# Hybrid decoder layer on eight cores: a new order of work in the first tile

## Chip, cores and metric

The kernel runs on the eight NeuronCores of one Trainium2 chip. The batch of 32 sequences is split: each core handles four sequences of 2048 positions and 1024 channels, and no core speaks to another. The metric is the device time in microseconds of the slowest core, as the median of several runs.

## What is computed

```python
def reference(x, mem, ...):
    h = rmsnorm(x, g_pre)
    proj = h @ w_in                       # 1024 -> 2048: pool, ssm, q, and a gate for each
    y_pool = pool_mixer(u_pool, w_pool, pool_scale)   # causal mean over 2, 4, 8, 16, minus identity
    y_ssm = s5_mixer(u_ssm, ...)          # complex diagonal state space, scan over time, gelu, GLU
    y_att = memory_attention(q, mem, g_mem, w_kv)     # 4 heads of 64 into 256 memory tokens
    y = concat([y_pool, y_ssm, y_att]) * silu(gate)
    return x + rmsnorm(y @ w_out, g_post)
```

## The kernel before

A core cuts its four sequences into eight tiles of 1024 positions (`T`), tile n = 0 to 7. Every engine has one program, a list of calls written out by hand, and the engines meet in semaphores; an engine takes its instructions strictly in the listed order, so a call that waits holds back all that is listed behind it.

Tiles 1 to 7 run in a steady loop. Tile 0 has a program of its own, since the weights are prepared in it, between its own matmuls:

- **u blocks.** Eight row blocks of x are normed (`square` on ACT, `front_rstd` on POOL, `h_scale` on DVE, L866), transposed on PE (L1384), copied (L515), and multiplied with the 384 ssm columns (`u_block`, L1402). `u_copy` (DVE, L873) empties each result. PE's block p waits for the u copy of block p-2.
- **W1 tables.** `w1_tables` (DVE, six operations of 1536 columns, L823) build the state input matrix, `w1_transpose` (PE, fp32, L1682) turns it in three steps, `w1_copy` (ACT, L698) stores it. The bank pX is shared by these steps.
- **q chunks** (`q_chunk`, PE, L1425) and the turning of u (`u_transpose`, L1454).
- **Memory.** `memory_kv` (L1634, L1639) makes keys and values of the memory tokens in bank pX; `kT_copy` (ACT) and `V_copy` (DVE, L1038) take them out. `state_in(0, 0)` (PE, L1487) writes pX next and so waits for both.
- **Fold.** The pool map is folded into the pool columns of `w_in`: four times `fold_transposes` (PE, fp32, L1652), `fold_T_copy` (ACT, L688), `fold_matmul` (PE, fp32, L1671), two `fold_copy` (ACT, L693). The first pool chunk waits for the last `fold_copy`.
- **State space tables.** `cl_tables(half)` (DVE, six operations of 864 columns each, L823 and L1121), `k_matrix` (PE, L1698), `k_copy` (DVE, L1140 and L1143), `t_matrix` (PE, L1714), `t_copy` (ACT, L703). `k_matrix(0)` waits for both halves of `cl_tables` and for the third operation of `rotate_in(0, 0)` (DVE, L909 to L918), which needs `state_in(0, 0)` and the rotation tables (ACT, L676 to L679).
- **Attention.** Four units u, each with `scores(u, 0)` and `scores(u, 1)` (PE, L1532), two `score_exp` (ACT, L546), `values(u)` (PE, eight matmuls, L1554), `den_inverse` (ACT, an Ln and an Exp, L554 and L556) and `att_scale` (DVE, L989). All scores of tile 0 go through the bank pS and all exponentials into the one buffer PT. `values(u)` waits for `att_scale(u-1)`, as both use pX.
- **Gate chunks** (`gate_chunk`, PE, L1425) fill in between, and `gate_phase(0)` closes the tile: y out, gelu, gates 2 to 7. PE's gate chunk 2 stands behind `state_in(0, 2)` in the list and waits for the SiLU of gate chunk 0 on ACT.

The casts of the gate weights (`gate_cast`, ACT, L492) are spread through the fold, and the loads of gate weights 4 to 7 wait on the SP queue each for the cast that frees its buffer. POOL's loads of `w_glu` and `w_out` wait for `k_matrix(2)`, and its scaling of `wkv` stands behind them.

Of the kernel before, what the change touches and what calls it, by code (L numbers as in the profile page):

```python
# [59 lines left out]
def build_nc(NB, L):  # L60
# [24 lines left out]
    with contextlib.ExitStack() as es:  # L85
# [70 lines left out]
        SS = [Area(SA_t[:]), Area(SA_t[:]), SB]  # L156
        xl = Area(wi.base.bitcast(F32))
# [183 lines left out]
        def glu_bank(n, u):  # L341
            return pX if u % 2 == 0 else (pB if n + 1 < N else pS)

# [144 lines left out]
        def scalar_program(e):  # L488
# [49 lines left out]
            def score_exp(n, u, mc):  # L538
                e.wait_ge(smm.sem, smm.at(n, u, mc))
                if u > 0 and mc == 0:  # L540
                    e.wait_ge(pvmm.sem, pvmm.at(n, u - 1))
                elif u == 0 and mc == 0 and n > 0:
                    e.wait_ge(att_g.sem, att_g.at(n - 1, 1))
                    e.wait_ge(u_t[0].sem, u_t[0].at(n))
                    e.wait_ge(u_t[1].sem, u_t[1].at(n))
                e.activation(out=PT.v([[1, 1024]], off=1024 * mc), in_=pS.v(), func=AF.Exp).then_inc(pexp.sem, 1)  # L546
# [127 lines left out]
            def rotation_tables():  # L674
                e.wait_ge(turns.sem, 1)
                e.activation(out=cosT.v(), in_=sinT.v(), func=AF.Abs).then_inc(tables.sem, 1)  # L676
                e.wait_ge(tables.sem, 1)
                e.activation(out=sinT.v(), in_=sinT.v(), func=AF.Sin, scale=-TWO_PI).then_inc(tables.sem, 1)
                e.activation(out=cosT.v(), in_=cosT.v(), func=AF.Sin, scale=-TWO_PI,  # L679
                             bias=small.v([[1, 1]], off=21)).then_inc(tables.sem, 1)  # L680
# [50 lines left out]
            w1_copy(0)  # L731
            w1_copy(1)
            w1_copy(2)
            q_copy(0, 0)
            ug_copy(0)
            ug_copy(1)
            q_copy(0, 1)
            ug_copy(2)
            kT_copy(0)
            rotation_tables()  # L740
            decay_rows(0, 0)
            fold_T_copy(0)
            fold_T_copy(1)
            fold_copy(0)
            fold_copy(1)
            fold_T_copy(2)
            gate_cast(0)
            fold_copy(2)
            fold_copy(3)
            fold_T_copy(3)  # L750
            gate_cast(1)
            fold_copy(4)
            fold_copy(5)
            gate_cast(2)
            fold_copy(6)
            fold_copy(7)
            gate_cast(3)
# [14 lines left out]
            for u in range(4):  # L772
                score_exp(0, u, 0)
                score_exp(0, u, 1)
                if u == 1:
                    pool_copy(0, 2)
                den_inverse(0, u)
# [38 lines left out]
        def vector_program(e):  # L816
# [557 lines left out]
        def tensor_program(e):  # L1374
# [54 lines left out]
            def q_chunk(n, a):  # L1429
                if a == 0:  # L1430
                    if n > 0:
                        e.wait_ge(glu_m.sem, glu_m.at(n - 1, 5))
                    else:
                        e.wait_ge(q_cast.sem, q_cast.at(7))
                else:
                    e.wait_ge(um_cp.sem, um_cp.at(n, order(n)[7]))
                bank = pB if a == 0 else pA
                proj_half(n, bank, 384 + 128 * a, 0)
                if n == 0 and a == 0:
                    w1_transpose(1)  # L1440
                proj_half(n, bank, 384 + 128 * a, 1).then_inc(qmm.sem, 1)
# [76 lines left out]
            def scores(n, u, mc):  # L1518
                a, half = divmod(u, 2)
                if u == 0 and mc == 0:  # L1520
                    if n == 0:
                        e.wait_ge(t_cp.sem, t_cp.at(2))
                    else:
                        e.wait_ge(yg_cp.sem, yg_cp.at(n - 1, 2))
                    e.wait_ge(q_cp.sem, q_cp.at(n, 1))
                    if tiles[n][1] == 0:
                        e.wait_ge(kT_cp.sem, kT_cp.at(tiles[n][0]))
                        e.wait_ge(V_cp.sem, V_cp.at(tiles[n][0]))
                else:
                    e.wait_ge(pexp.sem, pexp.at(n, u - (1 - mc), 1 - mc))  # L1530
                for hh in range(2):
                    ins = e.matmul(pS.v([[1, 512]], off=512 * hh),  # L1532
                                   lhsT=kT.v([[1, 128]], off=a * 256 + mc * 128, p0=64 * hh, np_=64),
                                   rhs=qT.v([[1, 512]], off=a * 1024 + half * 512, p0=64 * hh, np_=64), start=True,
                                   stop=True)
                ins.then_inc(smm.sem, 1)

            def values(n, u):
# [11 lines left out]
                for mc in range(2):  # L1550
                    for part in range(2):
                        for hh in range(2):
                            w = ones.v() if part else Vv.v([[1, 64]], off=mc * 256 + a * 128 + 64 * hh)
                            ins = e.matmul(pX.v([[1, 512]], off=512 * part, p0=64 * hh, np_=64), lhsT=w,  # L1554
                                           rhs=PT.v([[1, 512]], off=(mc * 2 + hh) * 512), start=mc == 0,
                                           stop=mc == 1)
# [16 lines left out]
            def gate_chunk(n, k, h=None):  # L1573
# [45 lines left out]
            def memory_kv(b):  # L1619
                mT = mem_area(b)  # L1620
                if b == 0:
# [10 lines left out]
                for a in range(2):  # L1632
                    for dc in range(8):
                        ins = e.matmul(pX.v([[1, 256]], off=256 * a), lhsT=wkv.v([[1, 128]], off=dc * 512 + a * 128),  # L1634
                                       rhs=mT.v([[1, 256]], off=dc * 256), start=dc == 0, stop=dc == 7)
                ins.then_inc(kvmm.sem, 1)
                for mc in range(2):
                    for dc in range(8):
                        ins = e.matmul(pX.v([[1, 256]], off=512 + 256 * mc),  # L1639
                                       lhsT=mT.v([[1, 128]], off=dc * 256 + mc * 128),  # L1640
                                       rhs=wkv.v([[1, 256]], off=dc * 512 + 256), start=dc == 0, stop=dc == 7)
                ins.then_inc(kvmm.sem, 1)
# [103 lines left out]
            pool_chunk(0, 0, 1)  # L1746
            k_matrix(0)
            pool_chunk(0, 1, 0)
# [3 lines left out]
            pool_chunk(0, 1, 1)  # L1752
# [11 lines left out]
            scores(0, 1, 1)  # L1764
            values(0, 1)
            scores(0, 2, 0)
            gate_chunk(0, 1, 0)
            scores(0, 2, 1)
            values(0, 2)
            scores(0, 3, 0)  # L1770
            gate_chunk(0, 1, 1)
            scores(0, 3, 1)
            values(0, 3)

            def gate_phase(n):
                y_out(n, 0)
                if n > 0:
                    gate_chunk(n, 0)
                y_out(n, 1)
                if n > 0:  # L1780
                    gate_chunk(n, 1)
                y_transpose(n, 0)
# [151 lines left out]
```

## Time and profile before

| | us |
|---|---|
| median of three runs (964.5 to 967.62) | 965.08 |
| the profiled execution | 961.03 |
| its span, slowest core (core 1) | 959.5 |
| spans of the eight cores | 951.5 to 959.5 |
| granted TensorE clock, mean of each core | 0.980 to 0.985 |

The profile is of one execution, core 1 where nothing else is said. Times are from the span's start. A granted clock of 1.00 is 2.4 GHz and 0.50 is 1.2 GHz. An "idle before" in a row is the time in which the engine stood still ahead of it, with the engine and line that ended the wait. An fp32 matmul counts twice in the trace, a transpose once: one `fold_matmul` is x16, one `k_matrix` x32, one `fold_transposes` or `w1_transpose` x8.

### The profile page before, as it was taken

The numbers are of one execution on the slowest core, as the hardware profiler recorded it, in microseconds if no ns is written. First come the engines' busy times: TensorE is split into PE (matmuls) and PEld (weight loads), VectorE is DVE, ScalarE is ACT, GpSimd is POOL, SyncE is SP. The second block draws the span as 40 slices with busy tenths as digits, with TensorE's granted clock in tenths as the row PEclk, the third lists the DMA queues.
The fourth block names the chain that finished last, engine by engine and source line by source line (L and its number), as shares of the span: only waits on it lengthen the run. The fifth ranks groups of instructions, "written<-read, shape, count | busy, mean of one in ns | idle before, by whom it ended". The sixth has DMA issues, their size and how long they took to land.

```text
span 959.5 us, 16671 instructions; the slowest of 8 cores (951.5 to 959.5 us)
## 1 busy us (share of the span) xinstructions
PE 904.2 (94%) x5520; PEld 447.2 (47%) x5520; DVE 674.6 (70%) x791; ACT 625.9 (65%) x911; POOL 182.8 (19%) x227
## 2 busy tenths in 40 slices
PE   1878959899999999999999999999999999999996
PEld 0566424444554445544555444544555444544542
DVE  4873639677777569667777569657878568667857
ACT  5666477557964688467863687367863787267754
POOL 1500601402122120312122110312031120301030
PEclk9997899999999999999999999999999999999999
DMA  8935704729865596529954596629855695229354
GB/s 240 252 72 162 119 9 99 166 61 200 216 149 124 117 243 157 119 49 214 230 136 99 131 257 138 124 54 231 202 129 100 146 253 139 45 39 221 92 176 176
DMA packets 124596, 141.24 MB, mean 147 GB/s; under 512 B 91808, under 2 KB 96608, under 8 KB 124512
## 3 DMA queue, kind: packets, MB, share of 16 engines
q1 hardware_dynamic: 113568, 107.01, 41.8%
q0 software_dynamic: 10800, 33.10, 20.3%
q8 instruction: 46, 0.75, 0.3%
q14 instruction: 38, 0.31, 0.1%
q10 hardware_dynamic: 144, 0.07, 0.0%
HBM read 88.57 MB, written 33.55 MB: 127 GB/s over the span
## 4 chain that ended last, share of the span: by engine, by line
PE 85%; DMA 6%; ACT 3%; DVE 2%; issue 2%; SPq 1%; POOL 1%; ACTq 0%; DVEq 0%; POOLq 0%
PE ps_all L1425 35%; PE ps_all L1612 22%; PE ps_all L1402 8%; PE ps_all L1418 7%; PE ps_all L1554 3%; DMA wkv<-w_kv 2%; PE ps_all L1532 2%; DMA csT<-x 2%; PE ps_all L1487 1%; PE ps_all L1512 1%; DMA out<-slot_a 1%; PE ps_all L1505 1%; PE ps_all L1671 1%; PE ps_all L1463 1%; PE ps_all L1714 1%
## 5 line engine op out<-in xcount | busy, mean ns | idle before, releaser
L1612 PE MATMUL ps_all<-late,Gt 128*128 128x512 bf16 x1024 | 231.5, 380 | 0.0
L1425 PE MATMUL ps_all<-slot_a,wi 128*128 128x512 bf16 x832 | 190.1, 385 | 1.6 <-ACT wi L693 1.3
L1425 PE MATMUL ps_all<-late,wi 128*128 128x512 bf16 x832 | 184.3, 379 | 0.2 <-DVE slot_a L972 0.2
L1612 PEld LDWEIGHTS ps_all<-late,Gt 128*128 128x128 bf16 x1024 | 95.6, 98 | 124.5 <-issue 17.1
L1425 PEld LDWEIGHTS ps_all<-slot_a,wi 128*128 128x128 bf16 x832 | 79.9, 99 | 97.5 <-issue 8.3
L1425 PEld LDWEIGHTS ps_all<-late,wi 128*128 128x128 bf16 x832 | 79.6, 98 | 94.3 <-issue 0.3
L1294 POOL TENSOR_TENSOR st_in<-st_in,small 128x1 f32<-128x1 f32 x72 | 53.1, 737 | 278.4 <-ACT junk L510 278.3
L564 ACT ACTIVATE junk<-ps_all 128x1024 bf16<-128x1024 f32 x64 | 65.5, 1024 | 56.4 <-PE ps_all L1612 54.7
L1301 POOL TENSOR_TENSOR Gt<-late,Gt 128x512 bf16<-128x512 f32 x48 | 57.1, 1190 | 120.5 <-DVE late L881 120.4
L972 DVE SCALAR_TENSOR_TENSOR late<-ps_all,st_out,gpost 128x1024 f32<-128x1024 f32 x40 | 51.2, 1281 | 39.8 <-ACT st_out L573 36.7
L510 ACT ACTIVATE junk<-xn 128x1025 bf16<-128x1025 f32 x67 | 70.8, 1056 | 12.8 <-DMA xn<-x 12.3
L1418 PE MATMUL ps_all<-Ug,wg 128*128 128x512 bf16 x288 | 71.1, 384 | 2.5 <-ACT Ug L583 2.5
L621 ACT ACTIVATE Gt<-ps_all 128x1024 bf16<-128x1024 f32 x48 | 48.9, 1022 | 34.0 <-PE ps_all L1425 33.9
L881 DVE SCALAR_TENSOR_TENSOR late<-late,ps_all 128x512 f32<-128x512 f32 x48 | 32.9, 685 | 51.4 <-ACT late L524 46.0
L546 ACT ACTIVATE PY<-ps_all 128x1024 bf16<-128x1024 f32 x64 | 64.6, 1010 | 2.6 <-PE ps_all L1532 2.5
L866 DVE TENSOR_SCALAR hb<-xn,st_in 128x1024 bf16<-128x1024 f32 x67 | 60.5, 903 | 6.1 <-POOL st_in L1294 6.0
L524 ACT ACTIVATE late<-ps_all 128x512 f32<-128x512 f32 x48 | 28.6, 595 | 54.4 <-PE ps_all L1418 54.1
L947 DVE TENSOR_TENSOR late<-late,csT 128x1032 f32<-128x1032 f32 x48 | 59.0, 1229 | 4.2 <-DVE late L925 2.6
L925 DVE TENSOR_TENSOR_SCAN late<-late 128x516 f32<-128x516 f32 x48 | 57.8, 1245 | 3.1 <-DVE late L918 1.9
L972 DVE SCALAR_TENSOR_TENSOR slot_a<-ps_all,st_out,gpost 128x1024 f32<-128x1024 f32 x24 | 30.8, 1282 | 33.0 <-ACT st_out L573 27.3
L600 ACT ACTIVATE Up<-ps_all 128x1024 bf16<-128x1024 f32 x24 | 24.6, 1024 | 45.0 <-PE ps_all L1425 45.0
L1017 DVE TENSOR_TENSOR_SCAN SA<-Up,ld 128x1040 f32<-128x1040 bf16 x16 | 37.2, 2324 | 23.3 <-ACT ld L609 22.1
(150 smaller groups left out, 1288.0 us busy)
## 6 DMA issues: line engine op xcount, KB each, us to landing
xn<-x SPq DMA_DIRECT2D x59, 512.0 KB, 4.5
out<-late SPq DMA_DIRECT2D x40, 512.0 KB, 5.8
late<-x POOLq DMA_DIRECT2D x32, 512.0 KB, 7.6
slot_a<-x POOLq DMA_DIRECT2D x24, 512.0 KB, 7.0
out<-slot_a SPq DMA_DIRECT2D x24, 512.0 KB, 5.6
Gt<-w_in SPq DMA_DIRECT2D x9, 512.0 KB, 17.1
xn<-mem SPq DMA_DIRECT2D x8, 512.0 KB, 4.4
wi<-x SPq DMA_DIRECT2D x8, 512.0 KB, 9.5
```

Of the source, the lines that this page charges most:

```text
L510: e.activation(out=junk.v([[1, 1025]]), in_=xb[xk(q)].v(), func=AF.Square, accum_out=st_in.v([[1, 1]], off=4 * (q % 3))).then_inc(fr_sq.se ...
L546: e.activation(out=PT.v([[1, 1024]], off=1024 * mc), in_=pS.v(), func=AF.Exp).then_inc(pexp.sem, 1)
L564: e.activation(out=junk.v([[1, 1024]]), in_=out_bank(n, j).v(), func=AF.Square, accum_out=st_out.v([[1, 1]], off=4 * (j % 2))).then_inc(o_ ...
L866: e.tensor_scalar(out=hb[q % 2].v(), in0=xb[xk(q)].v([[1, 1024]]), scalar1=st_in.v([[1, 1]], off=o + 1), scalar2=32.0, op0=ALU.mult, op1=A ...
L925: e.tensor_tensor_scan(out=g.v(), data0=T3.v(), data1=g.v(), initial=0.0, op0=ALU.mult, op1=ALU.add).then_inc(scan.sem, 1)
L947: e.tensor_tensor(out=p2, in0=ir, in1=cs, op=ALU.mult).then_inc(rout.sem, 1)
L972: e.scalar_tensor_tensor(out=ons[n % 2][k].v(), in0=out_bank(n, j).v(), scalar=st_out.v([[1, 1]], off=o + 2), in1=gpost.v(), op0=ALU.mult, ...
L1301: e.tensor_tensor(out=gv, in0=TT.v([[1, 512]], off=516 if u % 2 else 1548), in1=gv, op=ALU.mult).then_inc(ssm_g.sem, 1)
L1402: ins = e.matmul(pA.v([[1, 384]], off=512 * (j % 2)), lhsT=hTs[n % 2].v([[1, 128]], off=j * 1024 + dc * 128), rhs=wi.v([[1, 384]], off=dc ...
L1418: ins = e.matmul(glu_bank(n, u).v([[1, 512]], off=512 * half), lhsT=wg.v([[1, 128]], off=ct * 768 + oc * 128), rhs=Ug[ct].v([[1, 512]], of ...
L1425: ins = e.matmul(bank.v([[1, 512]], off=512 * h), lhsT=wi.v([[1, 128]], off=dc * 2048 + col), rhs=hTs[n % 2].v([[1024, 4], [1, 128]], off= ...
L1612: ins = e.matmul(out_bank(n, j).v([[1, 512]], off=512 * h), lhsT=Gt.v([[1, 128]], off=c * 1024 + j * 128), rhs=wo.v([[1, 512]], off=c * 10 ...
```

## The change

Only tile 0 changes. No computation is added or dropped. In PE's order, the q chunk 0 comes right behind the u blocks, ahead of the memory transposes. The fold is interleaved with the W1 transposes, `memory_kv` is cut into its key part and its value part and put around the last `fold_matmul`, and `state_in(0, 0)` goes behind the first half of the first pool chunk. On DVE, five of the six W1 operations go behind row scalings and u copies, and `V_copy(0)` is directly followed by `cl_tables(1)`, now ahead of `rotate_in(0, 0)`. On ACT, the fold copies come first, the rotation tables are split, and the gate casts go behind the fold. In attention the second score half has the bank pB and odd units write their exponentials to a second buffer, `PT_odd`; scores of the next unit are issued ahead of `values(u)`, `den_inverse(u-1)` comes behind the exponentials of unit u, and gate chunk 1 moves into the gate phase.

```diff
+        PT_odd = Area(SB.base[:, 0:1024].bitcast(BF16))
+        def score_bank(n, mc):
+            return pB if n == 0 and mc == 1 else pS
+        def exp_rows(n, u):
+            return PT_odd if n == 0 and u % 2 else PT
...
@@ score_exp (ACT) @@
-                if u > 0 and mc == 0:
+                if n == 0:
+                    if u > 1 and mc == 0:
+                        e.wait_ge(pvmm.sem, pvmm.at(0, u - 2))
+                elif u > 0 and mc == 0:
                     e.wait_ge(pvmm.sem, pvmm.at(n, u - 1))
...
@@ ACT's order @@
-            w1_copy(0)
-            w1_copy(1)
-            w1_copy(2)
             q_copy(0, 0)
+            q_copy(0, 1)
+            fold_T_copy(0)
             ug_copy(0)
             ug_copy(1)
-            q_copy(0, 1)
+            fold_T_copy(1)
             ug_copy(2)
-            kT_copy(0)
-            rotation_tables()
-            decay_rows(0, 0)
-            fold_T_copy(0)
-            fold_T_copy(1)
+            w1_copy(0)
             fold_copy(0)
             fold_copy(1)
+            w1_copy(1)
             fold_T_copy(2)
-            gate_cast(0)
             fold_copy(2)
             fold_copy(3)
+            w1_copy(2)
             fold_T_copy(3)
-            gate_cast(1)
             fold_copy(4)
             fold_copy(5)
-            gate_cast(2)
+            kT_copy(0)
+            rotation_tables(0)
             fold_copy(6)
             fold_copy(7)
-            gate_cast(3)
+            rotation_tables(1)
+            rotation_tables(2)
+            decay_rows(0, 0)
+            for p in range(4):
+                gate_cast(p)
...
             for u in range(4):
                 score_exp(0, u, 0)
+                if u == 0:
+                    pool_copy(0, 2)
                 score_exp(0, u, 1)
-                if u == 1:
-                    pool_copy(0, 2)
-                den_inverse(0, u)
+                if u > 0:
+                    den_inverse(0, u - 1)
+            den_inverse(0, 3)
...
@@ DVE's order @@
             def mem_copy():
+                e.wait_ge(wr_ready.sem, 1)
...
             h_scale(("x", 0, 3))
-            w1_tables(0, 1)
             h_scale(("x", 0, 4))
             u_copy(0, 0)
-            w1_tables(0, 2)
             h_scale(("x", 0, 5))
             u_copy(0, 1)
-            w1_tables(1, 0)
             h_scale(("x", 0, 6))
             u_copy(0, 2)
             h_scale(("x", 0, 7))
             u_copy(0, 3)
+            w1_tables(0, 1)
+            u_copy(0, 4)
+            u_copy(0, 5)
+            w1_tables(0, 2)
+            u_copy(0, 6)
+            u_copy(0, 7)
+            w1_tables(1, 0)
+            h_scale(("m", 0, 0))
             w1_tables(1, 1)
-            u_copy(0, 4)
+            h_scale(("m", 0, 1))
             w1_tables(1, 2)
-            u_copy(0, 5)
-            h_scale(("m", 0, 0))
-            u_copy(0, 6)
-            h_scale(("m", 0, 1))
-            u_copy(0, 7)
             mem_copy()
             table_turns()
             cl_tables(0)
             V_copy(0)
+            cl_tables(1)
+            skip_diagonals()
             carry_in(0, 0)
             rotate_in(0, 0, 0)
             rotate_in(0, 0, 1)
-            cl_tables(1)
-            skip_diagonals()
             k_copy(0)
...
@@ scores (PE) @@
+                elif n == 0:
+                    if u == 0:
+                        e.wait_ge(pool_cp.sem, pool_cp.at(0, 2))
+                    else:
+                        e.wait_ge(pexp.sem, pexp.at(0, u - 1, mc))
...
@@ gate_chunk (PE) @@
-                elif k < 2:
-                    e.wait_ge(pool_cp.sem, pool_cp.at(n, 1 + k))
+                elif k == 0:
+                    e.wait_ge(pool_cp.sem, pool_cp.at(0, 1))
+                elif k == 1:
+                    e.wait_ge(pexp.sem, pexp.at(0, 3, 1))
...
@@ PE's order @@
                 u_block(0, j)
+            q_chunk(0, 0)
             transposes(("m", 0, 0))
             transposes(("m", 0, 1))
-            w1_transpose(0)
-            q_chunk(0, 0)
-            w1_transpose(2)
+            q_chunk(0, 1)
+            fold_transposes(0)
             u_transpose(0)
             u_transpose(1)
-            q_chunk(0, 1)
+            fold_transposes(1)
             u_transpose(2)
-            memory_kv(0)
-            fold_transposes(0)
-            fold_transposes(1)
-            state_in(0, 0)
+            w1_transpose(0)
             fold_matmul(0)
+            w1_transpose(1)
             fold_transposes(2)
             fold_matmul(1)
+            w1_transpose(2)
             fold_transposes(3)
             fold_matmul(2)
+            memory_kv(0, (0,))
             fold_matmul(3)
+            memory_kv(0, (1,))
             pool_chunk(0, 0, 0)
+            state_in(0, 0)
             pool_chunk(0, 0, 1)
+            pool_chunk(0, 1, 0)
             k_matrix(0)
-            pool_chunk(0, 1, 0)
+            pool_chunk(0, 1, 1)
             k_matrix(1)
             t_matrix(0)
             k_matrix(2)
-            pool_chunk(0, 1, 1)
             t_matrix(1)
             state_in(0, 1)
             t_matrix(2)
             pool_chunk(0, 2, 0)
             scores(0, 0, 0)
             pool_chunk(0, 2, 1)
+            gate_chunk(0, 0, 0)
             scores(0, 0, 1)
-            gate_chunk(0, 0, 0)
-            values(0, 0)
-            scores(0, 1, 0)
             gate_chunk(0, 0, 1)
...
+            for u in U:
+                if u < 3:
+                    scores(0, u + 1, 0)
+                    scores(0, u + 1, 1)
+                values(0, u)
```

## Rows read from the trace of the kernel before

**Rows 1.** The page: busy time of PE, share of the span, instructions.
```profile
PE 904.2 (94%) x5520; PEld 447.2 (47%) x5520; DVE 674.6 (70%) x791; ACT 625.9 (65%) x911; POOL 182.8 (19%) x227
```

**Rows 2.** Stretches (from:to, length, each engine's busy time, clock, DMA).
```profile
67.00:85.00 18.00, 15.32 (x80) 14.82 (x80) 9.42 (x11) 10.14 (x15) 0.00 (x0) 0.62 0.28 86
...
124.00:129.30 5.30, 3.56 (x21) 1.33 (x22) 2.60 (x4) 3.12 (x5) 0.00 (x0) 1.00 0.00 0
...
170.50:959.50 789.00, 781.07 (x4656) 372.33 (x4656) 569.95 (x650) 515.28 (x768) 145.51 (x168) 1.00 0.64 149
```

**Rows 3.** PE in order of time, 30 to 60 us (start, duration, what, idle before).
```profile
34.57 0.61 PE L1384 MATMUL ps_all<-identb,hb 128*128 128x128 bf16 x8 [0.92 <-DVE hb L866]
...
41.55 1.46 PE L1402 MATMUL ps_all<-wi,slot_a 128*128 128x384 bf16 x8 [0.67 <-DVE Tg L873]
...
50.83 1.04 PE L1682 MATMUL ps_all<-late 128*128 128x128 f32 x8
...
52.60 3.62 PE L1425 MATMUL ps_all<-slot_a,wi 128*128 128x512 bf16 x16
...
58.64 1.91 PE L1634 MATMUL ps_all<-late,wkv 128*128 128x256 bf16 x16 [1.98 <-DMA wkv<-w_kv]
```

**Rows 4.** PE in order of time, 67 to 92 us.
```profile
67.47 3.30 PE L1671 MATMUL ps_all<-Up 96*128 96x96 f32 x16 [2.86 <-ACT Up L688]
...
80.94 3.14 PE L1671 MATMUL ps_all<-Up,PY 96*128 96x96 f32 x16 [1.29 <-ACT wi L693]
85.37 5.09 PE L1425 MATMUL ps_all<-slot_a,wi 128*128 128x512 bf16 x16 [1.29 <-ACT wi L693]
90.39 1.92 PE L1698 MATMUL ps_all<-late 64*16 64x128 f32 x32
```

**Rows 5.** PE of core 0 in the same part of the program.
```profile
69.58 1.92 PE L1671 MATMUL ps_all<-Up,PY 96*128 96x96 f32 x16
71.34 1.04 PE L1652 MATMUL ps_all<-late,wi 128*96 128x128 f32 x8
```

**Rows 6.** DVE in order of time.
```profile
24.59 1.75 DVE L823 TENSOR_TENSOR late<-late,wg 128x1536 f32<-128x1536 f32 x1
...
62.40 0.69 DVE L1038 CAST Vv<-ps_all 128x512 bf16<-128x512 f32 x1 [3.34 <-PE ps_all L1639]
...
65.78 1.22 DVE L909 TENSOR_TENSOR late<-ps_all,csT 128x1024 f32<-128x1024 f32 x1 [2.66 <-ACT csT L679]
...
69.84 1.05 DVE L823 TENSOR_TENSOR late<-wg 128x864 f32<-128x864 f32 x1
...
77.11 0.55 DVE L823 TENSOR_TENSOR late<-late 16x384 f32<-16x384 f32 x1 [0.41 <-DVE late L1121]
92.43 0.28 DVE L1140 TENSOR_TENSOR PY<-ps_all,late 16x128 bf16<-16x128 f32 x1 [14.77 <-PE ps_all L1698]
...
119.89 0.69 DVE L989 TENSOR_TENSOR PY<-ps_all,ld 128x512 bf16<-128x512 f32 x1 [5.70 <-ACT ld L556]
```

**Rows 7.** ACT in order of time.
```profile
66.10 1.00 ACT L688 ACTIVATE Up<-ps_all 96x1024 f32<-96x1024 f32 x1
...
118.47 0.60 ACT L554 ACTIVATE ld<-ps_all 128x512 f32<-128x512 f32 x1 [1.80 <-PE ps_all L1554]
...
119.69 1.01 ACT L546 ACTIVATE PY<-ps_all 128x1024 bf16<-128x1024 f32 x1
```

**Rows 8.** PE in order of time, 95 to 145 us.
```profile
95.93 2.13 PE L1714 MATMUL ps_all<-PY,shift 16*128 16x512 bf16 x16
...
105.08 3.66 PE L1714 MATMUL ps_all<-PY,shift 16*128 16x512 bf16 x16 [0.70 <-ACT Tg L703]
...
112.20 0.41 PE L1532 MATMUL ps_all<-SA,kT 64*128 64x512 bf16 x2
...
144.78 14.77 PE L1425 MATMUL ps_all<-slot_a,wi 128*128 128x512 bf16 x64 [0.33 <-ACT PY L621]
```

**Rows 9.** The chain that ended last, end of attention.
```profile
133.30 1.05 PE ps_all L1554 x8
```

More of the change, by code:

```diff
@@ L545, in score_exp @@
                     e.wait_ge(u_t[1].sem, u_t[1].at(n))
-                e.activation(out=PT.v([[1, 1024]], off=1024 * mc), in_=pS.v(), func=AF.Exp).then_inc(pexp.sem, 1)
+                e.activation(out=exp_rows(n, u).v([[1, 1024]], off=1024 * mc), in_=score_bank(n, mc).v(),
+                             func=AF.Exp).then_inc(pexp.sem, 1)
             def den_inverse(n, u):
@@ L672, in scalar_program, with rotation_tables @@
             e.activation(out=identb.v(), in_=identf.v(), func=AF.Copy).then_inc(ident_cp.sem, 1)
-            def rotation_tables():
-                e.wait_ge(turns.sem, 1)
-                e.activation(out=cosT.v(), in_=sinT.v(), func=AF.Abs).then_inc(tables.sem, 1)
+            def rotation_tables(k):
+                if k == 0:
+                    e.wait_ge(turns.sem, 1)
+                    e.activation(out=cosT.v(), in_=sinT.v(), func=AF.Abs).then_inc(tables.sem, 1)
+                    return
                 e.wait_ge(tables.sem, 1)
-                e.activation(out=sinT.v(), in_=sinT.v(), func=AF.Sin, scale=-TWO_PI).then_inc(tables.sem, 1)
+                if k == 1:
+                    e.activation(out=sinT.v(), in_=sinT.v(), func=AF.Sin, scale=-TWO_PI).then_inc(tables.sem, 1)
+                    return
                 e.activation(out=cosT.v(), in_=cosT.v(), func=AF.Sin, scale=-TWO_PI,
@@ L1438, in q_chunk @@
                 proj_half(n, bank, 384 + 128 * a, 0)
-                if n == 0 and a == 0:
-                    w1_transpose(1)
                 proj_half(n, bank, 384 + 128 * a, 1).then_inc(qmm.sem, 1)
@@ L1531, in scores @@
                 for hh in range(2):
-                    ins = e.matmul(pS.v([[1, 512]], off=512 * hh),
+                    ins = e.matmul(score_bank(n, mc).v([[1, 512]], off=512 * hh),
                                    lhsT=kT.v([[1, 128]], off=a * 256 + mc * 128, p0=64 * hh, np_=64),
@@ L1554, in values @@
                             ins = e.matmul(pX.v([[1, 512]], off=512 * part, p0=64 * hh, np_=64), lhsT=w,
-                                           rhs=PT.v([[1, 512]], off=(mc * 2 + hh) * 512), start=mc == 0,
+                                           rhs=exp_rows(n, u).v([[1, 512]], off=(mc * 2 + hh) * 512), start=mc == 0,
                                            stop=mc == 1)
@@ L1617, in out_half, with memory_kv @@
                     ins.then_inc(omm.sem, 1)
-            def memory_kv(b):
+            def memory_kv(b, parts=(0, 1)):
                 mT = mem_area(b)
-                if b == 0:
+                if parts == (1,):
+                    pass
+                elif b == 0:
                     e.wait_ge(memT_cp.sem, memT_cp.at(0, 1))
@@ L1631, in memory_kv @@
                     e.wait_ge(rin.sem, rin.at(b * NT, 0, 2))
[L1632 to L1642, printed above, removed]
+                if 0 in parts:
+                    for a in range(2):
+                        for dc in range(8):
+                            ins = e.matmul(pX.v([[1, 256]], off=256 * a), lhsT=wkv.v([[1, 128]], off=dc * 512 + a * 128),
+                                           rhs=mT.v([[1, 256]], off=dc * 256), start=dc == 0, stop=dc == 7)
+                    ins.then_inc(kvmm.sem, 1)
+                if 1 in parts:
+                    for mc in range(2):
+                        for dc in range(8):
+                            ins = e.matmul(pX.v([[1, 256]], off=512 + 256 * mc),
+                                           lhsT=mT.v([[1, 128]], off=dc * 256 + mc * 128),
+                                           rhs=wkv.v([[1, 256]], off=dc * 512 + 256), start=dc == 0, stop=dc == 7)
+                    ins.then_inc(kvmm.sem, 1)
             def fold_transposes(i):
@@ L1758, in tensor_program @@
             pool_chunk(0, 2, 1)
+            gate_chunk(0, 0, 0)
             scores(0, 0, 1)
-            gate_chunk(0, 0, 0)
-            values(0, 0)
-            scores(0, 1, 0)
             gate_chunk(0, 0, 1)
[L1764 to L1773, printed above, removed]
+            for u in U:
[3 more added lines that the diff above has]
+                values(0, u)
             def gate_phase(n):
@@ L1778, in gate_phase @@
                     gate_chunk(n, 0)
+                else:
+                    gate_chunk(0, 1, 0)
                 y_out(n, 1)
@@ L1781, in gate_phase @@
                     gate_chunk(n, 1)
+                else:
+                    gate_chunk(0, 1, 1)
                 y_transpose(n, 0)
```

## The prediction

> **What bounds the kernel now.** I read the page first. PE is busy 94% of the span [rows 1], so the question is only where it is not. The table of stretches answers that: from 170.5 us to the end it works 781.07 of 789.00 us at full clock [rows 2], and what remains there is about one per cent of idle. The first tile holds the rest: 904.2 - 781.1 = 123 busy us in the first 170.5, so 47 us of idle, and slow clock beside it. As the later tiles are a full PE queue whose work is unchanged, a microsecond won or lost when tile 0 ends should arrive at the end whole. Next I went through PE, DVE and ACT of tile 0 in order of time. The reader should see three kinds of loss. PE stands still at single spots of the u blocks, in front of the memory matmuls (1.98 us for the `w_kv` load) [rows 3] and around the fold (2.86, 1.29, 1.29 us, all for ACT) [rows 4]. In the fold the clock is low, 0.62 on average [rows 2], and one `fold_matmul` takes 3.1 to 3.3 us [rows 4] where core 0 has one of 1.92 at full clock [rows 5]. And attention runs as a serial chain between PE, ACT and DVE [rows 7 to 9].
>
> I take five milestones of before: end of the u blocks 43.0 us (41.55 + 1.46) [rows 3]; first pool chunk 85.37; `k_matrix(0)` 90.39 [rows 4]; `scores(0, 0, 0)` 112.20; gate chunk 2 at 144.78 [rows 8]. I work out each for the new order.
>
> **U blocks.** PE has three stalls here, 0.53, 0.92 (shown) and 0.67 us (shown) [rows 3], because row scalings and u copies stood behind W1 operations of 1.75 us [rows 6]. Following the new DVE list with the old durations, block 7 ends at 41.2, a gain of 1.8. DVE owes the W1 operations later: the last ends at about 48.3, after the two memory scalings.
>
> **q chunks and the start of the fold.** A q chunk is 3.62 us [rows 3]. Chunk 0 runs 41.2 to 44.9; the second memory transpose waits for its scaling until 46.7 (a stall of 1.3, new); chunk 1 runs 47.4 to 51.0. The first fold transposes start at 51.0, and with 0.95 us for each fp32 transpose step (1.04 with its tail [rows 3, 5]) and 0.55 for each turning of u, PE reaches `fold_matmul(0)` at 55.6. That waits for `ug_copy(2)`, the fifth copy of about 1 us on ACT [rows 7] after q chunk 1: 56.9, a second stall of 1.3. The `w_kv` load, which ended PE's wait at 58.64 [rows 3], is now wanted only after 66 us: hidden.
>
> **Fold, to V_copy.** At full clock PE then has four `fold_matmul` at 1.9 (7.6), two fold and two W1 transposes (3.8) and both memory parts (3.6): 15.0 us back to back. ACT's copies between (about 1.0 each [rows 7]) stay within this; I checked each, the closest is 0.3 us ahead. So `memory_kv`'s values end at 71.9 and pool chunk 0 begins there, against 85.37: 13.5 us earlier. Bounds: nothing better than 71.9. The worst is half clock throughout, by 3.30 for 1.92 [rows 4, 5] and double for the rest: plus 1.4 x 4 + 3.8 + 3.6 = 13, `V_copy` at 85. The rows show low clock in the fold after stalls of 1.29 as well as 2.86 us, and full clock where core 0 had no long stall. The new list has one stall of 1.3 and then none, so I take one low stretch, plus 2: values end at 73.9.
>
> The Trainium skill ("TensorE: Matmul & The Clock Gate", HAM oscillation) says that it is long idle gaps which drop the clock. By that rule the fold would stay at full clock and `t_matrix(2)` too; the trace disagrees, as the row at 80.94 has 3.14 us after 1.29 of idle [rows 4]. Its result is the first rival below.
>
> **Where most of that gain goes.** This is the main point. `k_matrix(0)` needs `cl_tables(1)` and `rotate_in(0, 0)`. Before, `V_copy` was over at 63.1 and DVE then had all it needed done by 77.7, and stood idle 14.77 us before `k_copy(0)` [rows 6]. Now `V_copy` is at 73.9, and everything queued behind it on DVE shifts along: `V_copy` 0.7, `cl_tables(1)` 7.0 (69.84 to 76.7), the diagonals 0.6, then three operations of `rotate_in` 3.4 (65.78 to 69.1): 11.9 us with the gaps [rows 6]. `k_matrix(0)` can start at 85.8, a gain of 4.6 and no longer 13.5. PE has only three half chunks and `state_in` for these 12 us (6.1), so it stands still some 6 us. If `V_copy` comes at 71.9 the start is at 83.8, at 85 it is 97.
>
> **k_matrix to the scores.** Before this took 21.8 us (90.39 to 112.20), with two pool half chunks. One of these is now ahead of it. At full clock: three `k_matrix` 5.6, three `t_matrix` 6.2 (2.13 each with tail [rows 8]), `state_in` 0.6, a wait for `t_copy(1)` 0.7, two half chunks 3.7: 16.8. The low clock after the stall of 6 us costs `k_matrix(0)` about 1.5 and the half chunk behind it 1.1 (5.09 for two half chunks at 85.37 [rows 4] where 3.62 is the full rate [rows 3]). The low clock that before shows at `t_matrix(2)` (3.66 for 2.1 [rows 8]) and in the next half chunk, 3.4 together, I keep, since the same weak matmuls stand ahead of it with less dense work between. Sum 22.8; bounds 19.4 and, with two further slow steps, 26. Scores at 108.6: gain 3.6.
>
> **Attention.** Before, from the scores to gate chunk 2: 32.6 us, of which four units take 22.15 (112.20 to 134.35) [rows 8, 9]. In the new order PE is ahead of ACT, and the period of a unit is the chain values 1.05 [rows 9], Ln and Exp 1.22 by their starts, `att_scale` 0.69 [rows 6, 7], plus semaphore gaps, and ACT's own load of two Exp and the pair (3.3): both give 3.3 a unit. The start is 6.9 us (table load, three ACT passes and the gate halves); `values(0)` ends at 7.95, then three periods and a half step bring `values(3)` to 18.4. From there to gate chunk 2 the list on ACT is unchanged: 144.78 - 134.35 = 10.4. Gate chunk 1 (3.6 us of PE, now behind) fits into that: PE's own work there is y out, two turnings and `state_in`, some 5 us. Sum 28.8, gain 3.8; bounds 0.4 (half clock in the values, 1.05 more in three periods, as PE gets only 1.8 busy us in 3.3) and 4.5. I take 3.4.
>
> **What costs nothing.** The moved gate casts end on ACT around 90 us, in its idle time; `gate_cast(7)` is wanted only by gate chunk 0 at about 110. The SP loads of gate weights 4 to 7 start some 4 us later each, and nothing else on SP waits until tile 1. The new wait in `mem_copy` is met at once, since the W1 operations stand ahead of it on DVE. POOL's loads and `wkv` scaling shift with `k_matrix(2)`, by a microsecond.
>
> **Sum.** 3.6 + 3.4 = 7.0 us. The profiled execution is 961.03 (span 959.5), it would become 954.0; the median of the runs is 4.05 higher, so 965.08 - 7.0 = 958.1 us.
>
> **Rivals.**
> - Full clock in the fold and at `t_matrix(2)`. For it: PE has fewer gaps; against: the rows above. It takes off 2.0 and 3.4: gain 12.4, 952.7. The skill's rule above would give this case. Chance 0.2.
> - Half clock in attention. PE's share falls to 55% of a period, with no gate chunks between; but the units of before ran at full clock at 67% (3.56 of 5.30 [rows 2]). Gain 3.6 + 0.4 = 4.0, 961.1. Chance 0.16.
> - The gain is given back, so that nothing changes: tile 1 starts with x loads behind gate-phase scalings. These move with tile 0's end, and PE is 99% busy behind 170.5 us. 965. Chance 0.07.
> - Slower: half clock from `fold_matmul(0)` to `V_copy`, place and price above. Each microsecond by which `V_copy` is late costs one, without cover; from 80.9 on there is no gain, at 85 a loss of 4: 969. It needs the clock to stay low through dense bf16 memory matmuls. Chance 0.07.
> - My forecast: chance 0.5, alone 954.5 to 961.5.
>
> **How the numbers follow.** About 0.3%, 2.9 us, is what a measurement of this kernel tells from no change. The forecast, the first rival and most of the second are beyond it: faster 0.80. The third and the rest of the second: 0.13. Slower 0.07. The range runs from 951.5, the first rival with the better bound of attention, to 964.0, which leaves out the fourth and most of the third.
>
> **What would show it.** In the new profile: last u block ends near 41; `fold_matmul` mostly 1.9 us; first pool chunk near 74; DVE busy without a gap from `V_copy` to `rotate_in`, PE idle about 6 us ahead of `k_matrix(0)` at 84 to 88 with a slow clock behind; scores 107 to 110; a unit of attention 3.3 us; gate chunk 2 at about 138. I am wrong if DVE is not what `k_matrix(0)` waits for, or if the stretch behind tile 0 grows.

## The result and the profile after

The changed kernel takes 960.1 us (median of 17 runs, 957.83 to 962.02) beside 964.6 for the kernel before in the same comparison. The ratio is 0.9951, interval 0.9939 to 0.9962: 0.5% or 4.5 us faster, where 7.0 were forecast. A repeat gave 960.08 and 0.9929 (0.9899 to 0.9959), so the repeat alone does not tell 4.5 us from 7.0. Executions in which the cores of one die ran at a clearly lower granted clock (up to 1129 us) are left out of all ratios and means here. The profiled execution took 958.77 us, its slowest core (core 1) 957.2.

PE of core 1 after, in order of time (start, duration, what, idle before):

```profile
46.83 0.61 PE L1402 MATMUL ps_all<-identb,hb 128*128 128x128 bf16 x8 [2.48 <-DVE hb L883]
...
56.72 2.00 PE L1698 MATMUL ps_all<-Up 96*128 96x96 f32 x16 [1.26 <-ACT Ug L543]
...
63.81 1.92 PE L1698 MATMUL ps_all<-Up 96*128 96x96 f32 x16
...
70.82 1.89 PE L1443 MATMUL ps_all<-slot_a,wi 128*128 128x512 bf16 x8
...
83.32 3.60 PE L1725 MATMUL ps_all<-late 64*16 64x128 f32 x32 [6.48 <-DVE late L932]
...
97.95 3.99 PE L1741 MATMUL ps_all<-PY,shift 16*128 16x512 bf16 x16 [0.70 <-ACT Tg L718]
...
105.40 0.61 PE L1553 MATMUL ps_all<-SA,kT 64*128 64x512 bf16 x2
...
120.62 0.64 PE L1575 MATMUL ps_all<-PY,Vv 128*64 128x512 bf16 x2 [1.44 <-DVE PY L1006]
...
124.95 0.64 PE L1575 MATMUL ps_all<-late,Vv 128*64 128x512 bf16 x2 [2.41 <-DVE PY L1006]
...
137.29 13.97 PE L1443 MATMUL ps_all<-slot_a,wi 128*128 128x512 bf16 x64 [1.16 <-ACT PY L632]
```

These answer to [rows 4, 8]. The first pool chunk is at 70.82 for 85.37, `k_matrix(0)` at 83.32 for 90.39, the scores at 105.40 for 112.20, gate chunk 2 at 137.29 for 144.78. The 6.48 us of idle ahead of `k_matrix(0)` end with the third operation of `rotate_in`, and the matmul behind them takes 3.60 us where it took 1.92.

DVE of core 1 after:

```profile
71.09 0.69 DVE L1056 CAST Vv<-ps_all 128x512 bf16<-128x512 f32 x1 [8.91 <-PE ps_all L1666]
71.70 1.05 DVE L840 TENSOR_TENSOR late<-wg 128x864 f32<-128x864 f32 x1
...
78.97 0.55 DVE L840 TENSOR_TENSOR late<-late 16x384 f32<-16x384 f32 x1 [0.41 <-DVE late L1139]
...
81.95 1.23 DVE L932 TENSOR_TENSOR late<-ps_all,csT 128x1024 f32<-128x1024 f32 x1
```

Beside [rows 6], DVE's idle time has moved: it is 8.91 us ahead of `V_copy` now, and from there to `rotate_in` DVE works through, but for the 0.41 us shown, while PE stands.

Stretches of core 1 after (columns as in [rows 2]):

```profile
57.00:71.00 14.00, 14.00 (x129) 13.57 (x128) 4.77 (x5) 10.70 (x16) 0.18 (x1) 1.00 0.02 4
...
83.30:88.80 5.50, 5.48 (x42) 3.35 (x43) 2.08 (x4) 3.69 (x3) 0.00 (x0) 0.65 1.02 346
...
120.60:124.90 4.30, 1.92 (x8) 0.62 (x8) 2.47 (x4) 2.13 (x3) 0.00 (x0) 0.50 0.00 0
...
163.00:957.20 794.20, 780.02 (x4656) 371.91 (x4656) 570.74 (x650) 515.72 (x768) 148.65 (x168) 1.00 0.64 149
```

On this core the fold runs at full clock, the last units of attention at half; other cores differ, as told below. In the last row PE is idle 14.2 us, and in [rows 2] 7.9 in nearly the same stretch: on this core part of the gain goes here.

One core says little on such differences. The table has means over the eight cores, from the same rows of every core: starts after the core's first matmul, then the stretch from the first GLU matmul (start of tile 1) to the last y transpose, which is in tile 7.

| us | k_matrix(0) | scores | gate chunk 2 | third y transpose | first GLU | later stretch |
|---|---|---|---|---|---|---|
| before | 75.9 | 97.2 | 130.1 | 149.8 | 155.1 | 741.8 |
| before, repeat | 75.6 | 97.1 | 129.8 | 149.6 | 154.4 | 741.5 |
| after | 72.7 | 93.8 | 124.4 | 143.0 | 149.1 | 743.5 |
| after, repeat | 71.7 | 92.8 | 124.0 | 142.9 | 149.3 | 745.2 |

Tile 0 hands over 6.0 us earlier (5.1 in the repeat), and the later stretch is 1.7 us longer (3.7 in the repeat). Each row is one execution, and its eight cores differ in the later stretch with a standard deviation of 1.5 to 3.1 us, so one such difference alone is weak. One path of the loss is in the chain that ended last, core 1 after:

```profile
218.87 7.06 DMA slot_a<-x
...
225.99 10.77 DMA out<-slot_a
...
236.92 1.29 DVE slot_a L989
...
238.35 3.61 PE ps_all L1443 x16
```

A residual add by DMA (7.06 us), the store behind it (10.77, where the median store is 5.8) and only then the next output norm in the same buffer, for which PE's gate chunk waits.

### The profile page after: what moved, and what is told of

It is laid out like the page before. It is cut to its first block, busy times and chain, and to the rows that moved or that the text cites. A ratio compares the mean times of both kernels' runs of the same rounds, so it can differ in the third digit from the quotient of the medians.

```text
span 957.2 us, 16672 instructions; the slowest of 8 cores (947.7 to 957.2 us)
## 1 busy us (share of the span) xinstructions
PE 896.7 (94%) x5520; PEld 441.0 (46%) x5520; DVE 680.8 (71%) x791; ACT 625.1 (65%) x911; POOL 183.4 (19%) x227
## 4 chain that ended last, share of the span: by engine, by line
PE 80%; DMA 8%; DVE 6%; issue 3%; ACT 2%; SPq 1%; DVEq 0%; ACTq 0%; POOL 0%; POOLq 0%
PE ps_all L1443 34%; PE ps_all L1635 18%; PE ps_all L1420 9%; PE ps_all L1436 7%; DMA out<-slot_a 3%; PE ps_all L1575 2%; DMA slot_a<-x 2%; DMA xn<-x 2%; PE ps_all L1553 2%; PE ps_all L1503 1%; PE ps_all L1528 1%; PE ps_all L1479 1%; PE ps_all L1521 1%; PE ps_all L1741 1%; DVE slot_a L989 1%
## 5 line engine op out<-in xcount | busy, mean ns | idle before, releaser
L1312 POOL TENSOR_TENSOR st_in<-st_in,small 128x1 f32<-128x1 f32 x72 | 56.8, 789 | 278.8 <-ACT junk L517 278.8
L898 DVE SCALAR_TENSOR_TENSOR late<-late,ps_all 128x512 f32<-128x512 f32 x48 | 32.9, 685 | 51.3 <-ACT late L531 45.6
L556 ACT ACTIVATE PY<-ps_all 128x1024 bf16<-128x1024 f32 x60 | 60.4, 1009 | 1.1 <-PE ps_all L1553 1.0
L1325 POOL DMA_DIRECT2D late<-x x32 | 27.6, 864 | 127.9 <-DVE late L989 127.9
L620 ACT ACTIVATE ld<-Up 96x1040 bf16<-96x1040 bf16 (+1 forms) x48 | 51.0, 1062 | 1.1 <-DVE SA L1034 0.4
```

Source lines behind the costliest of these rows:

```text
L556: e.activation(out=exp_rows(n, u).v([[1, 1024]], off=1024 * mc), in_=score_bank(n, mc).v(), func=AF.Exp).then_inc(pexp.sem, 1)
L1312: e.tensor_tensor(out=st_in.v([[1, 1]], off=o + 1), in0=st_in.v([[1, 1]], off=o), in1=small.v([[1, 1]], off=20), op=ALU.pow).then_inc(fr_r ...
```

## The experiments

Every kernel was timed beside the kernel before; kernels of one group ran on one chip, each group on another. "Mean core" is by how much the mean span of the eight cores is shorter than that of the kernel before in the same group; its standard error is 0.3 to 0.7 us.

**First group: the repeat, the two halves of the change, and the DVE order.**

> The changed kernel once more, for a second profile of its cores. The theory: tile 0 ends about 7 us earlier than before on the mean core (149.8 us became 143.0 us from the first matmul to the third y transpose), and tiles 1 to 7 take about 2.5 us longer (746.7 became 749.7) by waits of the output norm for stores; both come back within 1 us. The rival: the longer later tiles were the luck of one execution, then they are back at 747 and the time is near 958. Expected 960, 0.9945 to 0.996 of before.

Measured: ratio 0.9929, mean core 5.5 us shorter, tile 0 as in the first profile (142.9), the later stretch 745.2. The longer later tiles came back in this profile. Yet over the executions of this group nearly all of what tile 0 gives arrives: 5.5 us on the mean core, where the first GLU matmul is 5.1 to 6.0 earlier.

The front part alone keeps the old banks, buffer and order of attention:

```diff
-        PT_odd = Area(SB.base[:, 0:1024].bitcast(BF16))
...
             scores(0, 0, 0)
             pool_chunk(0, 2, 1)
+            scores(0, 0, 1)
             gate_chunk(0, 0, 0)
+            values(0, 0)
+            scores(0, 1, 0)
...
```

> The change without its attention part (old banks, one exponential buffer, old order of units). By the traces it should win the 3.4 us with which the scores start earlier and 1 us less than the whole change at most: 0.9965 to 0.9985 of before. If attention carries nothing it is as fast as the whole change, 0.995.

Measured: 0.9960 (0.9937 to 0.9983), mean core 3.8 us. First GLU at 151.1, 4.0 earlier than before; later stretch 744.5.

The attention part alone is the reverse:

```diff
+        PT_odd = Area(SB.base[:, 0:1024].bitcast(BF16))
...
             scores(0, 0, 0)
             pool_chunk(0, 2, 1)
+            gate_chunk(0, 0, 0)
             scores(0, 0, 1)
-            gate_chunk(0, 0, 0)
-            values(0, 0)
...
```

> The kernel before with the attention part of the change alone. By the traces the stretch from the scores to the third y transpose is 3.4 us shorter (52.6 became 49.2 on the mean core), so 0.9965 to 0.998 of before, less what the later tiles give back. If half clock in the units eats the whole gain, 1.000.

Measured: 0.9966 (0.9943 to 0.9990), mean core 2.4. The third y transpose comes at 146.2, 3.6 us earlier, but the first GLU only 2.5 (152.6). Later stretch 741.2. The parts add to 6.2 us, the whole gives 5.5, which their errors do not tell apart.

The DVE order:

```diff
             cl_tables(0)
-            V_copy(0)
             cl_tables(1)
             skip_diagonals()
+            V_copy(0)
             carry_in(0, 0)
```

> The changed kernel with cl_tables(1) and the diagonals ahead of V_copy(0) on DVE, where DVE stood idle for 8.91 us. If what k_matrix(0) waits for is the DVE queue behind V_copy, it can start 6 to 7 us earlier (about 76.5 instead of 83.3 us), without PE's stall of 6.5 us, and PE is not slowed behind it: tile 0 ends 6 to 9 us earlier, the whole is at 0.987 to 0.990 of before. The rival, that k_matrix(0) would then wait as long for the rotation tables of ACT (over at 73.3 us) or that the clock falls anyway: a gain below 3 us over the changed kernel.

Measured: `k_matrix(0)` 6.4 us earlier, as expected (66.3 for 72.7 on the mean core), but the scores at 93.4 for 93.8, and the time 0.9969 (0.9942 to 0.9996), mean core 5.5: no gain over the changed kernel. The DVE queue was the cause of the stall. Behind it stood two things, another wait and a low clock. First the wait, PE and then ACT of core 0 in this kernel:

```profile
79.39 1.92 PE L1725 MATMUL ps_all<-late 64*16 64x128 f32 x32
81.25 1.90 PE L1443 MATMUL ps_all<-slot_a,wi 128*128 128x512 bf16 x8
87.45 3.23 PE L1725 MATMUL ps_all<-late 64*16 64x128 f32 x32 [4.31 <-ACT Up L611]
```

```profile
81.15 1.15 ACT L499 ACTIVATE wi<-Gt,small 128x1024 bf16<-128x1024 f32 x1 [0.70 <-DMA Gt<-w_in]
85.25 1.15 ACT L499 ACTIVATE wi<-Gt,small 128x1024 bf16<-128x1024 f32 x1 [2.95 <-DMA Gt<-w_in]
86.31 1.00 ACT L611 ACTIVATE Up<-ps_all 128x1024 bf16<-128x1024 f32 x1
```

`k_matrix(1)` writes the bank that the copy of pool chunk 0 empties; on ACT that copy stands behind `gate_cast(5)`, which waits 2.95 us for its weights. Their load waits for an early cast, and the change has moved the early casts behind the fold.

This stall is 4.3 us on the mean core. But from `k_matrix(0)` to the scores it takes 27.1 us, and 19.6 in the next kernel below, which has no such stall. The other 3.2 us are mostly clock, the second half of the rival put down for this run. Core 1 works at a granted clock of 0.50 from 86 to 110 us, and cores 2 and 6 show the same slow matmuls:

```profile
87.32 3.60 PE L1725 MATMUL ps_all<-late 64*16 64x128 f32 x32 [4.29 <-ACT Up L611]
90.85 4.02 PE L1741 MATMUL ps_all<-PY,shift 16*128 16x512 bf16 x16
94.80 3.60 PE L1725 MATMUL ps_all<-late 64*16 64x128 f32 x32
```

On core 0 the third `k_matrix` is back at 1.92. Core 1 needs 23.7 us from `k_matrix(1)` to the scores and core 5 needs 15.6; core 1 is the slowest of this run.

**Second group: the next waits taken away.** The first kernel has the DVE order and, on ACT:

```diff
             for p in range(4):
                 gate_cast(p)
-            for p in range(4, 6):
-                gate_cast(p)
             pool_copy(0, 0)
-            gate_cast(6)
+            gate_cast(4)
             e.wait_ge(cl_ready.sem, cl_ready.at(1))
...
             t_copy(0)
-            gate_cast(7)
+            gate_cast(5)
             pool_copy(0, 1)
             t_copy(1)
+            gate_cast(6)
             t_copy(2)
+            gate_cast(7)
```

> The changed kernel with cl_tables(1) ahead of V_copy(0) on DVE, and on ACT the copy of pool chunk 0, the state table copies and the t copies ahead of the casts of gate weights 5 to 7. In the run with the DVE order alone, k_matrix(0) started 6.4 us earlier and k_matrix(1) then waited for that pool copy, which stood behind a cast that waited for its weights. If that was the next thing late, the scores come 4 to 7 us earlier than in the changed kernel (87 to 89 us from the first matmul on the mean core, instead of 93), the mean core 4 to 6 us. The rival, that another wait or the clock takes it again: under 2 us.

Measured: 0.9867 (0.9841 to 0.9893), mean core 12.4. `k_matrix(0)` at 65.6, the scores at 85.2, the first GLU at 140.9: 8.2 us earlier than in the changed kernel, and the mean core gains 6.9 more than the repeat did, more than expected. PE of core 7, its slowest, has one stall of 0.70 us between `k_matrix(0)` and the scores, and the three `k_matrix` take 1.92. So the gain is the wait and the slow clock that came behind it:

```profile
78.39 1.92 PE L1725 MATMUL ps_all<-late 64*16 64x128 f32 x32
80.25 1.90 PE L1443 MATMUL ps_all<-slot_a,wi 128*128 128x512 bf16 x8
82.08 1.92 PE L1725 MATMUL ps_all<-late 64*16 64x128 f32 x32
...
97.34 0.61 PE L1553 MATMUL ps_all<-SA,kT 64*128 64x512 bf16 x2
```

The gate phase:

```diff
-                here = ((0, 1), (2, 2), (3, 3), (5, 4), (6, 5)) if n == 0 else ((3, 5), (5, 6))
+                here = ((0, 1), (2, 2), (3, 3), (6, 4), (6, 5)) if n == 0 else ((3, 5), (5, 6))
```

> The changed kernel with the square of the fifth x block of tile 1 two gate chunks later on ACT, behind the third y copy. In the profiles with the new attention PE waits 2.2 us for that copy ahead of the first GLU matmul, 1 us longer than with the old one, as ACT stands in the square for an x load. If that is where 1 us of the gain goes, the stretch from the third y transpose to the first GLU matmul falls from 6.1 to 4.5 us or less and the time by 1 to 2 us. The rival: the later row scaling makes the u blocks of tile 1 wait instead, the time stays or rises by 1 us.

Measured: the stretch from the third y transpose to the first GLU is 4.0 us for 6.1 to 6.4, so the wait was named rightly. The time is 0.9947 (0.9927 to 0.9968), mean core 5.9 us: not told apart from the 5.5 of the repeat. Part of the reason is right behind the first GLU matmul, where PE of core 1 now stands for ACT and DVE:

```profile
162.43 1.46 PE L1436 MATMUL ps_all<-Ug,wg 128*128 128x512 bf16 x6 [0.48 <-ACT Gt L632]
...
165.90 1.46 PE L1436 MATMUL ps_all<-Ug,wg 128*128 128x512 bf16 x6 [0.71 <-DVE late L898]
```

On the mean core these two waits are 1.3 us, and at most 0.2 in the kernels that keep the square in its place. So some 0.8 of the 2.1 us are left; the rival, that tile 1 waits instead, is in good part what happened.

The filling:

```diff
-                for hh in range(2):
+                for hh in (0, 1) * (3 if n == 0 and u > 1 else 1):
                     ins = e.matmul(score_bank(n, mc).v([[1, 512]], off=512 * hh),
```

> The changed kernel with each score matmul of units 2 and 3 of tile 0 issued three times into the same bank, pure filling for PE, 2.8 us of extra work. If it is PE's share of work that lets its clock fall to half in the units, the clock stays at full speed, values take 1.05 us and not 1.7 to 2.1, and a unit 3.4 to 3.6 us instead of 4.2: the values of the last unit end about as early as in the changed kernel or up to 1 us earlier in spite of the extra work. The rival: the clock falls as before and the extra work adds 2 to 4 us to the stretch from the scores to the last values (20.7 us on the mean core).

Measured: 0.9930 (0.9907 to 0.9954), mean core 7.1. From the scores to the last values it takes 19.7 us on the mean core, where the changed kernel takes 20.1 and 20.7, in spite of the extra matmuls. These are some 1.7 us by the rows, not the 2.8 expected: twelve score matmuls take 1.47 us at full clock where four take 0.60. The same stretch of core 1, first in the changed kernel, then with the filling:

```profile
113.00:126.60 13.60, 7.54 (x42) 2.43 (x40) 5.89 (x9) 9.10 (x12) 0.00 (x0) 0.68 0.08 13
```

```profile
113.00:126.60 13.60, 8.84 (x64) 3.28 (x64) 8.25 (x11) 9.63 (x13) 0.00 (x0) 0.93 0.29 53
```

The clock holds at 0.93 instead of 0.68, and the matmuls of values of unit 2 are at full speed; in unit 3, which has no scores to fill with, they are slow again on this core:

```profile
119.67 1.47 PE L1553 MATMUL ps_all<-SA,kT 64*128 64x512 bf16 x12
122.15 0.41 PE L1575 MATMUL ps_all<-PY,Vv 128*64 128x512 bf16 x2 [1.01 <-DVE PY L1006]
...
125.62 0.64 PE L1575 MATMUL ps_all<-late,Vv 128*64 128x512 bf16 x2 [2.41 <-DVE PY L1006]
```

The steps from one `values` to the next are 4.05, 3.46 and 3.46 us on all eight cores here. Without filling the first is 4.04 too, and each of the other two is 3.46 or, where the clock is at half, up to 4.33. The other kernel with the filling also has 19.7 from the scores to the last values; the eight with the new attention and no filling have 20.1 to 20.9.

> cl_pool and sq_late in one kernel. If both name the right wait, the gains add: mean core 5 to 8 us under the changed kernel, 0.987 to 0.990 of before. The rival: what is saved in front is lost behind, and it is as fast as the better of the two.

Measured: 948.74 us, 0.9876 (0.9844 to 0.9909), mean core 13.8 for 12.4: first GLU at 138.5, 10.6 us ahead of the changed kernel. The times of the slowest core do not tell it from the first kernel of this group; the mean core points to 1.4 us more, at an error of 0.5.

**Third group: where the later tiles lose.** Two kernels without the residual adds of tiles 0 to 6, so that their output lacks x there:

```diff
-                    e.wait_ge(x_add[k].sem, x_add[k].at(n, j))
+                    e.wait_ge(o_n.sem, o_n.at(n, j))
...
                 for j in range(8):
-                    residual(n - 1, j)
```

> The kernel before once more, for a second profile. In its first profile the stretch from the first GLU matmul to the last y transpose took 741.8 us on the mean core; in six profiles with the front part of the change 743.3 to 745.2. If the front part lengthens the later tiles, this comes to 741 to 742 again; if the first profile was lucky, to 743 or more. The time ratio is 1.000.

Measured: 1.0015 (0.9991 to 1.0039), later stretch 741.5. So two profiles without the front part have 741.8 and 741.5, and that with attention alone 741.2. The nine profiles with the front part and the adds have 742.2 (the filling) to 745.2 (the repeat). All nine are longer than the three, by 2.2 us in the mean.

> The kernel before without the residual adds of tiles 0 to 6: their reads of x are left out and the store waits for the output norm directly, so the output lacks x there. The chain from an output norm over the add and the store to the norm four blocks on then loses about 7 us of transfer, and PE's waits for output norms (0.4 to 5 us each, in some cores) should vanish: the stretch from the first GLU matmul to the last y transpose near 740 us on every core.

Measured: 0.9975 (0.9955 to 0.9995), later stretch 740.7, with a standard deviation of 0.8 us over the cores (3.1 in the kernel before, repeated).

> The changed kernel without the residual adds of tiles 0 to 6, as in the one above. If what the change gives back in the later tiles (about 2 us on the mean core) is waits for stores behind the output norms, the later stretch is as short here as in the kernel before without adds, and the gain of the mean core is the 6.0 us that the first GLU matmul is earlier. The rival, that something else lengthens the later tiles: 2 us remain between the two.

Measured: 0.9907 (0.9880 to 0.9935), later stretch 741.0, standard deviation 0.6. Between these two kernels the mean core is 954.2 and 948.4, a gain of 5.8 us, and the first GLU is 154.5 and 148.8, 5.7 earlier. Without the adds everything that tile 0 gains arrives.

> The changed kernel with all that helped: cl_tables(1) ahead of V_copy(0), the pool copy and the table copies ahead of late casts, the fifth square two gate chunks later, and the score matmuls of units 2 and 3 three times. 0.985 to 0.988 of before, up to 1.5 us better than without the filling. The rival: the filling gains nothing here, 0.988 to 0.990.

Measured: 944.71 us beside 960.63, ratio 0.9826 (0.9794 to 0.9858), mean core 15.1, better than expected. This is the fastest kernel of the study, 15.9 us or 1.7% under before, three times what the change itself gave. What the filling adds is not shown by the time: the interval overlaps that of the kernel without it, 0.9876 (0.9844 to 0.9909) on another chip, and the first GLU matmul is at 138.5 in both.

## Why the prediction was right, and where it was not

The time came out at 960.1 us for 958.1. Several steps missed in both directions, so that it is so near is in part luck: the second rival's 961.1 is nearer still. On the mean core the gain was 5.7 us at gate chunk 2, where the sum said 7.0; a further 1.1 came between gate chunk 2 and the third y transpose, which the sum did not have. Before, those gate chunks began at a low clock and took 14.77 us on core 1; now they take 13.97.

**U blocks, q chunks, fold: right in kind.** The stalls of the later u blocks went. The one ahead of the second memory transpose came, with 2.48 us and not 1.3; the one ahead of `fold_matmul(0)` was 1.26 for 1.3 forecast. The load of `w_kv` was hidden.

**Clock in the fold: mis-sized.** I took "one low stretch, plus 2". Four cores (1, 3, 4 and 6) had none; the other four had one, which cost 1.6 us between `fold_matmul(0)` and the end of the values. The first rival was right in this half on half of the cores. In its other half, `t_matrix(2)`, the low clock that I kept came on five cores (3.99 us) and not on three (2.12). My reading "full clock where core 0 had no long stall" was wrong: before, core 0 had the same stall as core 1 ahead of its first `fold_matmul`, and was at full clock again by the second.

```profile
65.23 2.91 PE L1671 MATMUL ps_all<-Up 96*128 96x96 f32 x16 [2.86 <-ACT Up L688]
```

The Trainium skill ("TensorE: Matmul & The Clock Gate", HAM oscillation) has long idle gaps of PE as what drops the clock. The trace disagrees with these as the only cause: the clock fell in attention on core 1 with no gap above 1.61 us ahead of the fall (2.41 later), and stayed up where the gaps were filled with work.

**The DVE queue behind V_copy: right.** PE idle 6.48 us on every core for "some 6", ended by `rotate_in`. `k_matrix(0)` is at 83.3 on core 1, half a microsecond below the best bound of 83.8, and at 85.2 on the mean core, for 85.8 forecast. That the DVE queue is what holds it, the DVE order has shown. The gain to here is 3.2 us on the mean core for 4.6 forecast, to the scores 3.4 for 3.6, since the stretch between them lost nothing where 1.0 was put down: two misses that cancel. On core 1 the gains are 7.1 and 6.8. The core whose rows I read stood 2.1 us behind the mean at `k_matrix(0)` before, and 1.9 ahead of it after, so the rest of its gain is the core and not the change.

**Attention: the mechanism right, the size a third short.** From the scores to gate chunk 2 the mean core went from 32.9 to 30.6 us, 2.3 for 3.4. The failing term is the period of a unit, "both give 3.3 a unit", and only part of it is the clock. The first period was 4.04 us on every core at full clock: ACT does both exponentials of unit 1 ahead of the inverse for which `values(1)` waits. The others were 3.46 at full clock and 4.33 at half (a pair of matmuls of values at 0.64 us for 0.41). So the second rival had a real mechanism, and the filling shows it; but a unit at half clock costs 0.87 us more, not 1.05, and it came in some units of some cores. With the filling the units still take 19.7 us for the 18.4 of the sum. The rival's own bound does not come out either: three times 1.05 from 3.8 leaves 0.65 and not 0.4.

**"The moved gate casts end on ACT around 90 us, in its idle time": this held only under cover.** It was the 6 us stall of PE that hid them. Taking that away showed their price, a stall of 4.3 us on the mean core, and in three cores a long stretch at half clock behind it.

**"A microsecond won or lost when tile 0 ends should arrive at the end whole": not whole.** 6.8 us are won at the third y transpose and 5.5 on the mean core in the repeat. 0.8 of it goes in the gate phase, where PE now waits longer for ACT, and ACT for an x load. This only comes with the new attention (gap 6.1 to 6.4 for 4.8 to 5.3); moving the square closed it, and opened 1.3 us of other waits behind it. The rest is small and its size is open: 1.7 and 3.7 us in two single profiles, at most 0.5 by the times of the repeat's group. Where it shows, it is in PE's waits for output norms, behind adds and stores. In the later stretch of the mean core these are 0.9 to 1.4 us in the three profiles without the front part, 2.5 and 2.7 in the changed kernel, and none in the two kernels without adds, in which the whole gain arrives. The third rival had the right kind of cause, a transfer, at another place. Why the chain is hit more often stays open. That tile 0 is shorter in front is not enough: the two kernels with the filling and the one with both new orders and the moved square have the front part too, and these waits are 0.9 to 1.1 us in them.

## What to carry to other kernels

Ahead of an instruction that releases a long queue, look for work of that engine that needs nothing new: one line on DVE and one order on ACT were worth more than the whole interleaving (6.9 us on the mean core beside 5.5). After each wait taken away, take the next profile, since a cost that was hidden by the stall is the next bound. Read gains of a few microseconds as means over cores, as the slowest core changes from run to run.

## What the runs showed of the hardware

In every profile with the front part, one DVE operation with two SBUF inputs, 0.69 us elsewhere, takes 7.83 us while POOL scales `wkv`; POOL's eight operations take 8.06 us instead of 10.65. In the kernel before the two such operations that met POOL took 0.95 and 1.02.

```profile
101.85 7.83 DVE L935 TENSOR_TENSOR late<-late 128x512 f32<-128x512 f32 x1
```

```profile
101.06 8.06 POOL L1368 TENSOR_TENSOR wkv<-wkv,small 128x512 bf16<-128x512 bf16 x8
```

The Trainium skill ("GPSIMD Engine Reference", Specifications) says that POOL shares its SBUF interfaces with VectorE and that they contend with DVE instructions of two SBUF inputs; the trace agrees, and the price can be the whole of POOL's stretch, over eight instructions of 1.1 us. Here it was free: behind the scans that follow it DVE of core 1 still stood idle for 3.9 us, for ACT.

More work on PE made it faster: some 1.7 us of useless matmuls shortened a serial stretch by 0.4 to 1.0 us. No wait was taken away; what differs in the traces is the clock.
